# Eight scatters of slot tokens and gates placed behind the third expert's gathers in a mixture-of-experts kernel

**Profiler page.** The page is one execution under the profiler, slowest core; times in us unless marked ns, Lnnn a source line. Parts: engine busy times, 40 slices in busy tenths (PEclk is TensorE's granted clock), DMA queues, the critical chain, the costliest instruction groups (busy, mean ns, idle before and its releaser), DMA issues.

```text
span 1007.6 us, 19162 instructions
## 1 busy us (share of the span) xinstructions
PE 934.4 (93%) x7418; PEld 754.4 (75%) x7418; DVE 609.6 (60%) x793; ACT 475.9 (47%) x760; POOL 218.7 (22%) x248
## 2 busy tenths in 40 slices
PE   8999999999999999869999799989999999999930
PEld 6778998886777777658887578868888888888820
DVE  3202823665565654766556686577677777777728
ACT  3212522235555554651113066476666666666614
POOL 3000000000000000011002366555344443342116
PEclk9999999999999999999999899999999999999975
DMA  9401120001100211169331389989999999999656
GB/s 254 65 21 42 43 63 21 1 1 46 39 22 21 66 30 42 42 198 354 126 126 56 83 189 350 295 291 343 321 309 313 322 313 317 316 307 330 189 154 250
DMA packets 104745, 168.19 MB, mean 167 GB/s; under 512 B 27856, under 2 KB 51408, under 8 KB 104688
## 3 DMA queue, kind: packets, MB, share of 16 engines
q1 hardware_dynamic: 88768, 145.05, 43.2%
q0 software_dynamic: 10800, 21.17, 9.0%
q10 hardware_dynamic: 5120, 1.20, 0.7%
HBM read 142.85 MB, written 24.54 MB: 166 GB/s over the span
## 4 chain that ended last, share of the span: by engine, by line
PE 82%; DVE 6%; DMA 4%; ACT 3%; issue 2%; POOL 1%; ACTq 1%; SPq 0%; POOLq 0%; DVEq 0%
PE bank L729 13%; PE bank L731 13%; PE bank L730 13%; PE pz L729 7%; PE pz L730 7%; PE pz L731 7%; PE pz L1074 5%; PE pz L1118 3%; PE pz L845 3%; PE bank L925 2%; PE bank L941 2%; DMA sum_scratch<-yA,tab 2%; DVE el L1682 1%; PE bank L1063 1%; DMA x_row<-in_x_dram 1%
## 5 line engine op out<-in xcount | busy, mean ns | idle before, releaser
L1682 DVE TENSOR_TENSOR el<-er,eh 128x1024 fp32r<-128x1024 f32 x192 | 227.9, 1237 | 57.8 <-ACT eh L1371 57.2
L1371 ACT ACTIVATE eh<-er 128x1024 fp32r<-128x1024 f32 x192 | 190.4, 1051 | 9.2 <-PE pz L731 9.2
L1615 DVE TENSOR_TENSOR_SCAN Qs<-Qs 128x128 f32<-128x128 f32 (+7 forms) x48 | 65.0, 1355 | 75.4 <-ACT Qs L1256 75.4
L729 PE MATMUL bank<-xT_hi,w_hi 128*128 128x512 f32 (+1 forms) x264 | 106.7, 404 | 1.9 <-DVE xT_lo L1500 1.9
L729 PE MATMUL pz<-eh,xh 128*128 128x512 f32 x256 | 102.4, 400 | 3.9 <-DVE xl L1688 2.3
L731 PE MATMUL bank<-xT_hi,w_lo 128*128 128x512 f32 (+1 forms) x264 | 102.8, 389 | 0.0
L730 PE MATMUL bank<-xT_lo,w_hi 128*128 128x512 f32 (+1 forms) x264 | 102.5, 388 | 0.0
L730 PE MATMUL pz<-el,xh 128*128 128x512 f32 x256 | 100.3, 392 | 0.0
L731 PE MATMUL pz<-eh,xl 128*128 128x512 f32 x256 | 100.2, 391 | 0.0
L555 POOL MEMSET rw<- 128x128 f32 x1 | 0.2, 204 | 423.4 <-DVE mix L1608 423.4
L729 PE MATMUL bank<-w_hi,xT_hi 128*128 128x384 f32 x192 | 65.0, 338 | 1.3 <-ACT kteN L1271 1.3
(11 more groups left out here) (284 smaller groups left out, 1834.8 us busy)
## 6 DMA issues: line engine op xcount, KB each, us to landing
er<-in_w_dram SPq DMA_DIRECT2D x192, 512.0 KB, 9.5
w_raw<-in_w_in_dram SPq DMA_DIRECT2D x21, 512.0 KB, 3.9
x_row<-in_x_dram SPq DMA_DIRECT2D x8, 512.0 KB, 9.7
xres<-in_x_dram SPq DMA_DIRECT2D x8, 512.0 KB, 5.6
x_scratch<-x SPq DMA_DIRECT2D x8, 512.0 KB, 2.8
sum_scratch<-x SPq DMA_DIRECT2D x8, 512.0 KB, 4.0
cx<-sum_scratch SPq DMA_DIRECT2D x8, 512.0 KB, 6.6
out_dram<-cx SPq DMA_DIRECT2D x8, 512.0 KB, 2.6
```

The lines of the kernel that those rows point to most:

```text
L729: pe.matmul(dst, lh, rh, start=(k == k_first), stop=False)
L1371: act.activation(eh[:, p, :], er[:, p, :], ACT.Copy).then_inc(S["eh_ok"], 1)
L1615: dve.tensor_tensor_scan(Qs[:, h, 0:W][:, ::-1], Qs[:, h, 0:W][:, ::-1], Qs[:, h, 0:W][:, ::-1], 1.0, ALU.mult, ALU.min).then_inc(S["scan_ ...
L1682: dve.tensor_tensor(el[:, p, :], er[:, p, :], eh[:, p, :].bitcast(F32), ALU.subtract).then_inc(S["el_ok"], 1)
```

**Old kernel.**

| | before |
|---|---|
| time, median of 3 runs | 1006.61 us (1002.42 to 1008.98) |
| profiled execution: its time, its span | 1009.29 us, 1007.6 us |
| granted TensorE clock, mean | 0.972 |
| busy: PE, DVE, ACT, POOL | 93%, 60%, 47%, 22% |
| chain that ended last, by engine | PE 82%, DVE 6%, DMA 4%, ACT 3%, issue 2%, POOL 1% |

**Task.**

```python
    scores = jax.nn.sigmoid((t @ router_w).astype(jnp.float32))
    sel = scores + router_bias.astype(jnp.float32)
    grp = sel.reshape(T, N_GROUPS, EXPERTS_PER_GROUP)
    grp_score = jnp.sum(lax.top_k(grp, 2)[0], axis=-1)
    _, top_group = lax.top_k(grp_score, 1)
    ...
    _, top_idx = lax.top_k(masked_sel, TOP_K)
    top_w = jnp.take_along_axis(scores, top_idx, axis=1)
    top_w = top_w / jnp.sum(top_w, axis=-1, keepdims=True)
    gate = jnp.sum(jax.nn.one_hot(top_idx, N_EXPERTS, dtype=jnp.float32) * top_w[..., None], axis=1)
    for e in range(N_EXPERTS):
        h = jax.nn.silu(t @ w1[e]) * (t @ w3[e])
        y = y + gate[:, e:e + 1] * (h @ w2[e])
```

**Patch.** The eight scatters of the second choice are issued behind the gathers of the third expert (index 2), no longer directly behind those of the first choice. Both sets are still waited for before the first table load.

```diff
             first_gather(1)
             scatter(0)
-            scatter(1)
             pool.wait_ge(S["xtr_ps"], NXR)
             pool.wait_ge(S["xg_in"], 48)
             first_gather(2)
+            scatter(1)
             for c in range(2):
                 pool.wait_ge(S[f"idl_st{c}"], 16 * NT)
```

**Outcome.** Run time went up by 1.1%.

| | before | after |
|---|---|---|
| time, median of 10 runs each | 1006.49 us (1002.42 to 1008.98) | 1016.80 us (1014.06 to 1019.97) |
| ratio | | 1.0107, 95% interval 1.0089 to 1.0125 |
| profiled execution: its time, its span | 1009.29 us, 1007.6 us | 1015.22 us, 1013.5 us |
| granted TensorE clock, mean | 0.972 | 0.969 |

The kernel became slower by 10.3 us.

A forecast was written before the change was run, and what follows sets the result against it. The path was taken to be GpSimd's serial stream (tables, gathers, second expert's accumulating store), with TensorE setting the pace behind it. 13 minus about 1.6 is 11.4 us, plus 1 for the clock: 1019 us, range 1012 to 1024.

The forecast's parts named there:

- table loads 13 us later: GpSimd's stream: the last scatter starts 11 to 15 us later, taken as 13 in the sum, and table loads move along.
- 1.6 us absorbed by the fourth expert's gather: Fourth expert's gather, 2.18 us behind its table's last index because of TensorE's transposes: about 1.6 us of delay is absorbed.
- no slack is left: TensorE, 46.64 of 50 us busy between 650 and 700: its 3.4 us idle show no slack; delay is not won back.
- the sum: Whole kernel: 13 minus about 1.6 is 11.4 us of delay, with 1 us taken for a lower clock.
- 1 us (0 to 3) for a lower clock: TensorE: a longer dry spell may lower the granted clock, an estimated 0 to 3 us, taken as 1.
- the wait for the store: Second expert's accumulating store, issued at 647.16: 9.80 us until ScalarE may overwrite the row buffer and make the next splits.
- the strongest way to not slower: DMA queues emptier once TensorE stalls: 9 us landings shrink, shift 5 us or less, 1010 us; within 1%: 0.26.
- TensorE sets the pace afterwards and wins nothing back: Behind the dry spell at 650 to 700: TensorE is busy all of the time, so a delay is not won back.

**Why the prediction was right, and which term was not.**

**The main cause.** GpSimd issues all indirect DMAs from one stream, in order. Moving eight scatters behind the third expert's gathers made it stand idle for 11.3 us until that expert's indices were known, and put the 2.6 us of the two gathers in front as well. The scatter table was complete, and the first table load issued, 12.1 us later. Everything that hangs on the tables came late: the second expert's gates (ScalarE's wait for them grew from 1.6 to 13.2 us), the fourth expert's gather, and the second expert's accumulating store, whose landing the third expert's buffers wait for. TensorE, which otherwise sets the pace, ran dry for 9.6 us instead of 3.4 and worked at 1.2 GHz in two stretches, the second of which cost 1.6 us. Counted from the first gather, ScalarE could use the gates 10.7 us later, the high part of the third expert's hidden values (hTh) came 7.8 us later, and the fifth's 9.4 us later. The time went from 1006.5 to 1016.8 us.

**Forecast: slower, 1019 us (1012 to 1024).** Right in direction and range; the measured 1016.8 us is 2.2 us below. It was forecast that the new order would cost because of the delay. It isn't the early gathers that cost: with the wait for the indices alone, the gathers left behind the scatters, the kernel still took 1009.7 us against 1005.7 (0.42% more), and with the gathers early but only four scatters behind them it took 1006.5 us, no loss against the same 1005.7 (ratio of the fast runs 1.0000, 0.9978 to 1.0023). In the change they matter as 2.6 us more of delay.

**Forecast: table loads 13 us later.** Measured 12.1. Right, worked out from the length of one scatter (1.29 us, 2.3 us when it is slow) and from when the indices are there.

**Forecast: 1.6 us absorbed by the fourth expert's gather, which used to wait for TensorE.** Right: its delay is 10.8 us where the table loads had 12.1, and its 2.18 us of other waiting fell to 0.27.

**Forecast: no slack is left, so the other 11.4 us cost one to one.** This step failed, though the sum came out near: 7.8 us came of it. The second expert's gates were used 10.7 us later, and 2.9 us of that were free. With half of the scatters moved they were used 2.9 us later and the third expert's hTh came not at all later; with the wait alone they were used 5.6 us later and hTh came 2.8 us later; in the change 10.7 and 7.8. In all three kernels hTh came 17.1 us behind the gates, the length of the run of weight splits and products on VectorE. The store gave slack as well: issued 3.5 to 11.3 us later, it landed 2.9 to 3.5 us faster. That TensorE was dry for 3.4 us in the kernel before showed that one wait lay on the path, not that lateness upstream of it passes through unchanged.

**Forecast: 1 us (0 to 3) for a lower clock.** Right, at 1.6 us: behind the wait for the store and two short gaps the granted clock fell to 0.50 where the fourth expert's hidden values are transposed, and 32 small matmuls took 2.94 us instead of 1.86. In the first dry spell, of 5.32 us, it fell to 0.50 too, and the matmuls of 512 columns started 0.43 us apart instead of 0.23, about 2 us of TensorE's time. But that cost the kernel nothing: VectorE set the pace there, and the kernel with the wait alone, at a clock of 1.00, needed the same 17.1 us from the gates to hTh. So by the traces the sum was too high by 3.6 us in the delay that counts (11.4 against 7.8: 0.7 of it a shorter delay, 2.9 the missed slack) and too low by 0.6 us of clock, 12.4 us forecast and 9.4 found. The medians differ by 10.3 us; that they came nearer to the forecast than the traces is chance, and the 0.9 us between the two stay unexplained. The Trainium skill, TensorE: Matmul & The Clock Gate, section What's actually happening, describes just these two levels, half rate when TensorE has been idle and full rate when it has been busy; the trace agrees (0.50 behind the spell of 5.32 us, 1.00 before it).

**Forecast: the strongest way to not slower, emptier queues and shorter landings.** It happened in part: the store took 6.4 us instead of 9.8. It took 6.3 to 6.9 us in the four kernels that issued it 5.5 us or more behind the third expert's split on ScalarE, and 8.9 to 10.6 us in the three that issued it at most 2.0 us behind it. In five of the seven ScalarE went on 11.5 to 12.4 us behind that split, whether the store had been issued 0.9 or 5.5 us behind it, so within that stretch an earlier store gains little. That it is weight loads still in flight that make the difference is likely, but no run isolated it. The Trainium skill, DMA: Bandwidth & Descriptors, section Anatomy of one DMA — SWDGE (gpsimd) path, gives a fixed 2.0 us plus the bytes divided by 436e3, for this store of 524288 bytes an estimated 3.2 us. In this kernel the rows measured 6.3 to 10.6 us to ScalarE's next instruction, two to three times as much.

**Which of the two waits?** The prediction named only the wait for the store and missed the one for the gates. Either can set the time: with the second expert written without its gates, so that the 13.2 us wait was gone, the kernel took 1015.7 us, the same, because ScalarE then waited 17.6 us for the store; with the stream behind the tables shortened by two multiplications, so that the store was issued 5.9 us earlier, it took 1013.4 us, only 3.4 us less, with the gates nearly as late (0.6 us earlier). In the change as made the gates' wait binds: up to the third expert's hTh 7.8 us are lost, and from there to ScalarE's next start behind the store nothing more (11.9 us in both kernels). Take it away, and the store's wait costs as much. What sets the time is the lateness of the stream that feeds both.

**Forecast: TensorE sets the pace afterwards and wins nothing back.** Right: the fifth expert was 9.4 us late, and the profiled spans, both counted from the first gather, differ by 9.5 us at the end.

**What to carry to other kernels.**

When one engine issues many DMAs in order, an item that waits for data computed elsewhere holds back everything behind it: before moving ready work behind it, read how long the engine would stand idle there, and what hangs on the work moved. A delay in such a stream is first eaten by the slack of each consumer, so test it with a half step: here tables 5 us late cost nothing and 12 us late cost 10. And if the delay does reach TensorE, ask which engine sets the pace behind the dry spell before you charge for the lower clock: here it cost nothing where VectorE did (first spell) and 1.6 us later on.

**What the runs showed of the hardware that was not expected.**

The landing time of the same accumulating store (128 rows of 1024 floats) went from 6.3 to 10.6 us over seven kernels, with no change in the store itself; it was 8.9 to 10.6 us where the store was issued at most 2.0 us behind the third expert's split on ScalarE, and 6.3 to 6.9 us where it was issued 5.5 us or more behind it. So the delay of a DMA's issue is not the delay of its landing. And a dry spell of 5.3 us was followed by some 4 us of matmuls at 1.2 GHz (634.9 to 639), about 2 us more of TensorE's time, which did not lengthen the kernel: from the gates to the third expert's hTh it was 17.14 us, as in two kernels with a clock of 1.00 all the way (17.14 and 17.15).
